# Late mixing of a two-layer decoder: states decayed by ScalarE, a fifth weight slot, and the samples' weighing interleaved with the first output products

**Trace summary.** The page is one execution under the profiler, slowest core; times in us unless marked ns, Lnnn a source line. Parts: engine busy times, 40 slices in busy tenths (PEclk is TensorE's granted clock), DMA queues, the critical chain, the costliest instruction groups (busy, mean ns, idle before and its releaser), DMA issues.

```text
span 1639.2 us, 23960 instructions
## 1 busy us (share of the span) xinstructions
PE 1576.5 (96%) x9916; PEld 1438.5 (88%) x9916; DVE 885.7 (54%) x1307; ACT 589.4 (36%) x830; POOL 502.1 (31%) x395
## 2 busy tenths in 40 slices
PE   7999999999898999999899999999998989999997
PEld 6999998668668999999899999966675789999996
DVE  4756432348844765534666653242787456554445
ACT  4533332231243533334653333322313354332463
POOL 1555201213212355410335541012322135443011
PEclk9999999999988999999999999999998799999999
DMA  8455455362125455455425544643521365555540
GB/s 232 132 155 146 124 153 126 119 134 73 52 76 139 118 142 151 130 169 183 110 78 154 154 131 141 158 127 88 132 74 27 91 147 154 146 143 153 149 131 33
DMA packets 375792, 208.00 MB, mean 127 GB/s; under 512 B 50426, under 2 KB 372900, under 8 KB 375556
## 3 DMA queue, kind: packets, MB, share of 16 engines
q1 hardware_dynamic: 373732, 199.13, 44.8%
q0 software_dynamic: 1664, 5.54, 1.2%
q10 hardware_dynamic: 288, 1.81, 0.3%
HBM read 199.60 MB, written 6.85 MB: 126 GB/s over the span
## 4 chain that ended last, share of the span: by engine, by line
PE 85%; DVE 8%; ACT 3%; DMA 2%; issue 1%; SPq 0%; POOL 0%; POOLq 0%; DVEq 0%; ACTq 0%
PE ps L1693 18%; PE ps L1694 18%; PE ps L1695 18%; PE ps L1800 7%; PE ps L1684 4%; PE ps L1974 2%; PE ps L1886 2%; PE ps L1701 2%; PE ps L1702 1%; PE ps L1705 1%; PE ps L1659 1%; DVE slot_lo L1153 1%; DVE probs L1485 1%; PE ps L2147 1%; DMA slot<-in_w_out 1%
## 5 line engine op out<-in xcount | busy, mean ns | idle before, releaser
L1153 DVE TENSOR_TENSOR slot_lo<-slot,slot_hi 128x2048 fp32r<-128x2048 f32 (+1 forms) x164 | 334.8, 2043 | 226.5 <-ACT slot_hi L857 226.5
L857 ACT ACTIVATE slot_hi<-slot 128x2048 fp32r<-128x2048 f32 (+1 forms) x164 | 280.1, 1708 | 406.5 <-DMA slot<-in_w_f_up 279.1
L1693 PE MATMUL ps<-u_hi,slot_hi 128*128 128x320 f32 x1344 | 419.1, 312 | 0.2 <-DVE slot_lo L1153 0.2
L1694 PE MATMUL ps<-u_lo,slot_hi 128*128 128x320 f32 x1344 | 414.2, 308 | 0.0
L1695 PE MATMUL ps<-u_hi,slot_lo 128*128 128x320 f32 x1344 | 413.4, 308 | 0.0
L711 POOL TENSOR_TENSOR hidden_tmp<-gate_out,up_out 128x320 f32<-128x320 f32 x88 | 225.3, 2561 | 271.6 <-ACT gate_out L922 271.3
L1693 PEld LDWEIGHTS ps<-u_hi,slot_hi 128*128 128x128 f32 x1344 | 252.1, 188 | 0.4 <-issue 0.4
L1695 PEld LDWEIGHTS ps<-u_hi,slot_lo 128*128 128x128 f32 x1344 | 252.4, 188 | 0.0
L1694 PEld LDWEIGHTS ps<-u_lo,slot_hi 128*128 128x128 f32 x1344 | 251.9, 187 | 0.0
L1694 PE MATMUL ps<-hidden_lo,slot_hi 128*128 128x320 f32 x704 | 217.8, 309 | 0.0
L1695 PE MATMUL ps<-hidden_hi,slot_lo 128*128 128x320 f32 x704 | 217.8, 309 | 0.0
(11 more groups left out here) (300 smaller groups left out, 2109.4 us busy)
## 6 DMA issues: line engine op xcount, KB each, us to landing
slot<-in_w_f_gate SPq DMA_DIRECT2D x88, 512.0 KB, 4.0
slot<-in_w_f_up SPq DMA_DIRECT2D x88, 512.0 KB, 5.3
slot<-in_w_f_down SPq DMA_DIRECT2D x64, 704.0 KB, 4.6
slot<-in_w_in SPq DMA_DIRECT2D x16, 1024.0 KB, 5.2
slot<-in_w_in SPq DMA_DIRECT2D x32, 256.0 KB, 4.3
slot<-in_w_ple_gate SPq DMA_DIRECT2D x8, 1024.0 KB, 5.2
state<-in_state_hgrn SPq DMA_DIRECT2D x8, 512.0 KB, 6.4
slot<-in_w_out SPq DMA_DIRECT2D x16, 256.0 KB, 4.4
```

The costliest lines, as they stand in the source:

```text
L857: act.activation(hi_of(name), slots[SLOT_OF[name]][:, 0:size_of(name)], ACT.Copy).then_inc(*named(hi_ready, *name))
L1153: dve.tensor_tensor(lo_of(name), slots[SLOT_OF[name]][:, 0:size_of(name)], hi_of(name).bitcast(F32), ALU.subtract).then_inc(*named(lo_read ...
L1693: pe.matmul(bank, hi(k), rhs_hi[k], start=(k == 0), stop=False)
L1694: pe.matmul(bank, hi(k), rhs_lo[k], start=False, stop=False)
```

**Timings so far.**

| what | value |
|---|---|
| median of three runs | 1633.33 us (1632.44 to 1635.08) |
| the profiled execution: time, span | 1640.98 us, 1639.2 us |
| TensorE busy | 1576.5 us, 96% of the span |
| VectorE busy | 885.7 us, 54% |
| ScalarE busy | 589.4 us, 36% |
| GpSimd busy | 502.1 us, 31% |
| mean granted clock of TensorE | 0.971 of full |
| 430 to 450 us: TensorE busy, granted clock | 15.77 of 20 us, 0.88 |
| 484 to 500 us: TensorE busy, granted clock | 15.50 of 16 us, 0.50 |
| 500 to 520 us: TensorE busy, granted clock | 16.63 of 20 us, 0.92 |

**Computes.**

```python
def decoder_layer(x, ...):
    h = x + 0.5 * rmsnorm(swiglu(...), n_f1_post)
    ...
    att = dsa_attention(q, k_all, v_all, iq, ik_all, iw, q_pos)   # top-k keys by an indexer, softmax, weighing
    o_hg, s_fin = hgrn2(hq, hf, hi, lb, s0)                       # S_new = decay * S + k^T v; 4 heads, 128 x 128 states
    o_hg = rmsnorm(o_hg, hg_norm) * jax.nn.silu(hgate...)
    mix = jnp.concatenate([att, o_hg.reshape(...)], axis=-1) @ w_out
    h = h + rmsnorm(mix, n_mix_post)
    h = h + 0.5 * rmsnorm(swiglu(rmsnorm(h, n_f2_pre), w_f2_gate, w_f2_up, w_f2_down), n_f2_post)
    ...
```

**Patch.** The decay of a head's states moves from one GpSimd instruction to eight ScalarE instructions, one for each sample, right behind the copy of that head's output. A fifth weight slot is placed over scratch memory; the third piece of `w_out` goes there, and the third and fourth pieces are loaded after the prompt's and the samples' weighing, no longer after the whole of the mixing. On VectorE the first states are added before the end of the top-k and the normalising of the first 128 tokens comes after it; the recurrent heads' norm comes before the samples' results. On TensorE the second head's own states come after the first turning of the probabilities, four slices of the gate projection move from ahead of the first head into the last, the products of `r_o` come before the samples' weighing, and between the pieces of that weighing stand the prompt columns of the first two output tiles. Other placements in memory follow from the fifth slot. The diff, cut:

```diff
-        ring(0, [(L, "out", i) for i in range(4)])
+        loads.extend(((L, "out", i), slot) for i, slot in enumerate((0, 1, 4, 2)))
         ring(0, ffn(2))
...
               + [f"state_s{h}{c}" for h in range(2) for c in "ab"] + ["pv1", "pv0"]
-              + ["state_s2a", "state_s2b", "ms_o", "state_s3a", "state_s3b", "pvs"]
-              + [f"r_o{h}" for h in range(HG)])
+              + ["state_s2a", "state_s2b", "ms_o", "state_s3a", "state_s3b"]
+              + [f"r_o{h}" for h in range(HG)] + ["pvs"])
 AUXA = _order(["p0", "p1"] + [f"kpages{k}" for k in range(4)] + [f"ipages{k}" for k in range(4)]
               + ["kT", "ikT", "key0", "key1", "key2", "o0", "o1"]
...
+        slots += [place(f"slot{i}", [P, WORDS], at=blocks_at + 4 * WORDS * b) for i, b in ((2, 1), (3, 2), (4, 3))]
         slot_hi = [place(f"slot{i}_hi", [P, WORDS], F32R, at=blocks_at + 4 * WORDS * b)
                    for i, b in enumerate((4, 5, 0, 3))]
         slot_lo = [place(f"slot{i}_lo", [P, WORDS], F32R, at=at) for i, at in enumerate(
-            (slots_at, slots_at + 4 * WORDS, blocks_at + 4 * WORDS, blocks_at + 8 * WORDS))]
...
-        out_hi = [place(f"out{i}_hi", [P, WORDS], F32R, at=work_at + 4 * WORDS * i) for i in range(2)]
+        out_hi = [place(f"out{i}_hi", [P, WORDS], F32R, at=at) for i, at in enumerate(
+            (blocks_at + 6 * 4 * WORDS, work_at + 4 * HG * T, blocks_at, blocks_at + 2 * 4 * WORDS))]
         p_tok = place("p_tok", [P, 3, PD], at=work_at)
         relu_p = place("relu_p", [P, NH, 256], at=work_at)
...
         def hi_of(name):
 
-            if name[1] == "out" and name[2] < 2:
+            if name[1] == "out":
                 return out_hi[name[2]][:, :]
             return slot_hi[SLOT_OF[name]][:, 0:size_of(name)]
...
                     dst = slot_of("out", i, 256)
                     c = slice(256 * i, 256 * i + 256)
-                    if i == 2:
-                        wait_of(sp, attended, L, "all")
+                    if i >= 2:
+                        wait_for = AUXD["pv0" if i == 2 else "pvs"]
+                        sp.wait_ge(auxd_done.sem, auxd_done.at(L, wait_for + 1))
                     load((L, "out", i), [
                         (dst[0:64, 0:4], wo[:, 0:256, c].rearrange("a (j d) n -> d (a j) n", d=HD)),
...
-                def decay_state(h):
-                    pool.wait_ge(auxa_done.sem, auxa_done.at(L, AUXA[f"o{h}"] + 1))
-                    last = ends[:, h, 1:1 + SEQS].rearrange("p (b a) -> p b a", a=1)
-                    pool.tensor_tensor(state[:, :, h, :], state[:, :, h, :], last.to_broadcast([P, SEQS, P]),
-                                       ALU.mult).then_inc(*once(state_decayed))
-
                 wait_of(pool, mix_read, L, "hi", 0, 2)
                 pool.wait_ge(auxa_done.sem, auxa_done.at(L, AUXA["ipages3"] + 1))
                 pool.wait_ge(masked.sem, masked.at(L, SOFT[1]))
                 own_values(0)
                 own_values(1)
-                wait_of(pool, ends_ready, L)
                 wait_of(pool, mix_read, L, "hi", 1, 2)
-                decay_state(0)
-                pool.wait_ge(auxd_done.sem, auxd_done.at(L, AUXD["state_s0b"] + 1))
-                own_values(2)
-                decay_state(1)
-                pool.wait_ge(auxd_done.sem, auxd_done.at(L, AUXD["state_s1b"] + 1))
-                own_values(3)
-                decay_state(2)
-                decay_state(3)
+                for h in (2, 3):
+                    pool.wait_ge(auxd_done.sem, auxd_done.at(L, AUXD[f"state_s{h - 2}b"] + 1))
+                    own_values(h)
 
                 pool.wait_ge(states_done.sem, states_done.at(L, 1))
...
                     act.activation(scaled[1][:, h, :], bank, ACT.Square).then_inc(*once(auxa_read))
+                    for b in range(SEQS):
+                        ins = act.activation(state[:, b, h, :], state[:, b, h, :], ACT.Copy,
+                                             scale=ends[:, h, 1 + b:2 + b])
+                    ins.then_inc(*once(state_decayed))
...
                 soft(L, 1)
                 soft(L, 0)
+                wait_of(act, ends_ready, L)
                 keep_head(0)
                 keep_head(1)
...
                                          accum_out=total[:, 2, pair:pair + 1])
                 ins.then_inc(*once(exped))
+                split_hi((L, "out", 0))
                 keep_head(2)
                 for k in range(3):
                     m = TOK_TILES[k][1]
                     auxa(L, f"pTs{k}", probsT_s[0:m, k, :, :],
                          lambda b, m=m: b[0:m, :].rearrange("p (n t) -> p n t", n=4))
                 keep_head(3)
-                split_hi((L, "out", 0))
                 act.wait_ge(inv_o_ready.sem, inv_o_ready.at(L, 1))
                 act.activation(inv_o[:, :], inv_o[:, :], ACT.Sqrt).then_inc(*once(r_o_ready))
-                split_hi((L, "out", 1))
                 wait_of(act, mix_read, L, "hgate", 1, 1)
                 act.activation(hgate[:, :, :], hgate[:, :, :], ACT.Silu).then_inc(*once(hg_exp))
+                split_hi((L, "out", 1))
                 warm_root()
+                act.wait_ge(auxd_done.sem, auxd_done.at(L, AUXD["pvs"] + 1))
+                split_hi((L, "out", 2))
                 nexts = (L, "gateup2", 0)
-                after = {0: (L, "out", 2), 1: (L, "out", 3), 3: nexts, 5: ahead(nexts, 1), 6: ahead(nexts, 2)}
+                after = {0: (L, "out", 3), 3: nexts, 5: ahead(nexts, 1)}
                 for j in range(KT):
                     tile_out(L, 1, j, (L, "out_tile", j))
                     if j == 1:
                         wait_of(act, stored, L)
                     split_hi(after.get(j))
                 root_of(L, "y", 1)
-                make_u(L, 2, 4, {7: [lambda: split_hi(ahead(nexts, 3))]})
+                make_u(L, 2, 4, {5: [lambda: split_hi(ahead(nexts, 2))], 7: [lambda: split_hi(ahead(nexts, 3))]})
                 root_of(L, "x", 2)
                 keep_r_pre(L, 2)
...
                 top_rounds(score_s[:, :], 3, TS)
                 feature_tile("hgate", 0, 0, hgate)
+                normalise(1)
                 top_rounds(score_s[:, :], 2, TS)
-                normalise(1)
-                normalise(0)
+                add_states(0)
                 feature_tile("hgate", 0, 1, hgate)
                 top_rounds(score_s[:, :], ROUNDS_S - 5, TS)
                 top_mask(score_s[:, :], mask_r[:, :])
                 dve.tensor_tensor(mask_r[:, PADS + PAST:], mask_r[:, PADS + PAST:].bitcast(F32), causal_s[:, :], ALU.add
                                   ).then_inc(*once(att_ready))
                 own(att_ready, L, 2)
-                add_states(0)
-                feature_tile("hgate", 1, 0, hgate)
+                normalise(0)
                 add_states(1)
                 for pair in range(4):
...
                 keep_attended("pv1", 128, 128)
                 keep_attended("pv0", 0, 128)
+                own(auxd_read, L, AUXD["pv0"] + 1)
+                dve.sem_inc(*named(attended, L, "prompt"))
                 dve.wait_ge(exped.sem, exped.at(L, SOFT["samples"]))
                 ch(dve.reciprocal(total[:, 2, 0:4], total[:, 2, 0:4]))
                 for pair in range(4):
                     ins = dve.tensor_scalar(probs_s[:, pair, :], probs_s[:, pair, :], total[:, 2, pair:pair + 1],
                                             None, ALU.mult)
                 ins.then_inc(*once(normed))
+                feature_tile("hgate", 1, 0, hgate)
+                add_states(2)
+                split_lo((L, "out", 0))
                 feature_tile("hgate", 1, 1, hgate)
-                add_states(2)
                 bank = auxd(L, "ms_o")
                 dve.tensor_scalar(inv_o[:, :], bank[:, 0:T], EPS, float(P) ** -2, ALU.add, ALU.mult
...
                 own(auxd_read, L, AUXD["state_s3b"] + 1)
                 dve.sem_inc(*once(states_done))
-                split_lo((L, "out", 0))
+                for h in range(HG):
+                    bank = auxd(L, f"r_o{h}")
+                    dve.scalar_tensor_tensor(out=o_hg[:, h, :], in0=o_hg[:, h, :], scalar=small[:, 8 + L:9 + L],
+                                             in1=bank[:, 0:T], op0=ALU.mult, op1=ALU.mult
+                                             ).then_inc(*once(auxd_read))
+                own(auxd_read, L, AUXD["r_o3"] + 1)
+                dve.wait_ge(hg_exp.sem, hg_exp.at(L, 4))
+                ch(dve.tensor_tensor(o_hg[:, :, :], o_hg[:, :, :], hgate[:, :, :], ALU.mult))
+                ch(dve.tensor_copy(mixed_hi[:, 4:8, :], o_hg[:, :, :]))
+                wait_of(dve, s_end_stored, L)
+                dve.tensor_tensor(mixed_lo[:, 4:8, :], o_hg[:, :, :], mixed_hi[:, 4:8, :].bitcast(F32),
+                                  ALU.subtract).then_inc(*named(attended, L, "hg"))
+                split_lo((L, "out", 1))
                 bank = auxd(L, "pvs").rearrange("p (b g j t) -> p j b g t", b=SEQS, g=2, j=4)
```

(106 more changed lines are left out.)

**Forecast.** The prediction took TensorE (96% busy) to bound the kernel. Its terms, 4 + 3 + 3.7 + 2 - 2 - 0.5, made about 10 us per layer, 21 us in all: 1612 us, range 1602 to 1624.

**Outcome.** The edit hardly moved the run time (-0.37%).

| kernel | median | ratio to the kernel before (95% interval) |
|---|---|---|
| before | 1633.33 us (5 runs) | 1 |
| changed | 1627.14 us (1623.27 to 1630.49, 5 runs) | 0.9963 (0.9946 to 0.998) |

The change is worth 6.2 us, not the 21 us of the forecast. The profiled execution of before (1640.98 us) lay 7.6 us above its median, so the two traces differ by more, 1639.2 against 1627.8 us. They show where the time changed, the medians how much.

The account below looks back on a forecast made before the run.

Parts of the forecast that it names:

- The step that failed: Late mixing, second head: without the standstill, turning the probabilities and the own states take 2.2 us each, another 3 us gained.
- a loss of 2 us per layer: Eight small ScalarE instructions added per head, partly ahead of copies TensorE's transposes need: about 2 us lost per layer.
- 4 plus 3 less 2: Late mixing, per layer: earlier state additions with turning in the gap 4 us, faster turning and own states 3, ScalarE minus 2.
- The late load of the third piece: Output weights: the third piece, loaded only after the mixing, makes TensorE wait; loading much earlier gains 3.7 us per layer.
- The interleaving: Samples' weighing mixed with output products fills waits around the norm, perhaps 2 us; splitting adds short matmuls, 0.5 in the sum.
- The strongest way to the other side: Decays hold ScalarE's copies, VectorE's longer list delays output products: 4 to 5 us per layer net loss, 1642 us; slower 0.08.

**Why the prediction was wrong.**

The forecast was 1612 us (1602 to 1624); the kernel took 1627.14 us. The direction was right, the range too low. (The terms of the sum add up to 10.2 us per layer and 20.4 us in all, not the 21 us stated; this changes nothing.)

**The main cause.** The changed kernel stands still where the old one stood still, only for another engine. In the old kernel TensorE waited 4.2 us per layer for VectorE to add the first head's states; in the changed one ScalarE puts eight decays of the second head's states, 2.32 us, ahead of the copies of the turned probabilities, and TensorE's transposes wait 2.15 us for the first of these copies. The granted clock falls to 1.2 GHz in both, for about 10 us. With those eight decays moved behind the copies, and nothing else, the kernel took 1612.01 us: 15.1 us less. With the decays of all heads back on GpSimd it took 1616.02 us. In both the clock stayed at 2.4 GHz from the first score products to the recurrent heads' norm.

**The step that failed** is "the turning and the 3.75 us of own states before it would take 2.2 us each without the standstill: another 3 us". It took the standstill as gone. The prediction had the decays in its sum, 2 us per head and partly ahead of copies that the transposes need, and that size was right (2.32 us), but it took them off as a loss of 2 us per layer beside the other terms. In the terms of the sum that loss was not 2 but about 7.6 us per layer, as moving the second head's eight decays saved 15.1 us in two layers. They were a new standstill in the same place, and with it slow products stayed: own states took 3.78 us (before 3.75), and behind them the sample scores and a later group of eight transposes (1.97 us, before 1.09) ran slowly in place of the first sixteen transposes. From the first score product to the recurrent heads' norm the forecast had "4 plus 3 less 2" us per layer; 0.4 and 0.1 us were measured in the two layers, and 6.9 and 6.7 us once the eight decays stood behind the copies.

What ScalarE pays also follows from the Trainium skill, page "ScalarE: Activation LUTs", section "What ACT_TABLE_LOAD costs": an ACTIVATE with one pointer operand costs 280 ns and 0.833 ns per element, less 93 ns where it follows another. For eight of 128 elements with a pointer scale that is an estimate of 2.35 us; the trace has 2.32 us.

**The late load of the third piece**, forecast at 3.7 us per layer. TensorE's wait for it (7.4 us in two layers) did go. But with the piece loaded as late as before the change the kernel took 1627.89 us, the same within the noise, and TensorE waited 1.5 us in both layers together. The wait was attributed to the load; most of it goes with the new order of the norm, the samples' results and the output products alone.

**The interleaving**, forecast at 2 us gained and 0.5 us lost per layer. In the changed kernel it cost. With the samples' weighing in one piece and whole output products behind it the kernel took 1622.04 us, 5.1 us less. The interleaved part runs wholly at 1.2 GHz; it fills no wait, and doubles the number of products for the first half of two output tiles. The price isn't fixed: from the recurrent heads' norm to the mean of the output's squares, kernels with the interleaving took 47.0 and 47.4 us where the low clock lasted 10 us, and 50.4 to 51.7 us where it lasted 16 to 20 us; without it they took 48.0 to 48.3 us at 17 us. Whether the interleaving changes how long the low clock lasts was not tested.

**The strongest way to the other side**, decays holding the copies at 4 to 5 us per layer more than is won, named the right mechanism. The decays cost 6.6 us per layer up to the weighing of the prompt, nearly the whole gain of that half, but they did not outweigh the gain of the rest.

That the kernel with the eight decays behind the copies lies on the forecast's 1612 us is in part luck: the late load and the interleaving, 5.2 us per layer of the forecast, showed no gain where they were taken out of the changed kernel.

What brought the 6 us is only narrowed down: in the traces it lies behind the recurrent heads' norm, the early load shows no part in it, and the interleaving works against it. That it is the new order there is argued from the waits, not shown by a run.

**What to carry to other kernels.**

When work moves from one engine to another, follow the receiving engine's instruction list and ask what stands behind the new work and who waits for that; a free engine is no free place in its order. Count slow products as won back only if every standstill ahead of them goes, since a shorter one in the same place can cost all of it. Before filling a gap with work from elsewhere, look at the granted clock there, and at what the place that gives the work is left with.

**What the runs showed of the hardware.**

The granted clock also falls where TensorE counts as busy. With the four gate slices taken out from between the last head's 8-column products, it was busy 3.81 of the 4 us to 476 us, and the clock went to 0.50 at their end, about 5 us sooner after the norm's first product than in the changed kernel; the time rose by 9.5 us. The other way round, with the decays on GpSimd, TensorE was busy in only 2.36 of the 4 us from 444 to 448, with waits of 1.14 and 0.50 us among transposes and sample scores, and the clock stayed at 1.00. Busy time in the profile alone doesn't tell where the clock goes. The Trainium skill, page "TensorE: Matmul & The Clock Gate", section "What's actually happening", says that "the default state is throttled, and activity releases the throttle". The standstill before the turned probabilities agrees: the clock fell behind a wait of 2.15 us and stayed up where that wait was 0.20 us.

The second low stretch, around the norm and the weighing, stayed in every kernel, and its length is not the kernel's alone: with the second head's decays behind the copies it lasted from about 476 to 487 us in layer 0, and about 20 us in layer 1, with the same instructions, and the time from the recurrent heads' norm to the mean of the output's squares was 47.04 and 51.70 us. What sets its length was not found.
